# DeltaNet opening rebuilt: key Gram blocks of 32 columns, first convolution taps on ScalarE, gates and keys two units ahead, GpSimd's substitution a step later, heads split early

**Profiler page.** How to read it: one execution, slowest core, us unless ns; L and a number is a source line. 1 busy time by engine, 2 the same in 40 slices (tenths; PEclk the granted TensorE clock), 3 DMA queues, 4 the chain that set the end, 5 groups by cost and what they waited for, 6 DMA issues and landing times.

```text
span 2403.9 us, 31383 instructions
## 1 busy us (share of the span) xinstructions
PE 2289.0 (95%) x11126; PEld 1860.9 (77%) x11126; DVE 1299.1 (54%) x1587; ACT 957.5 (40%) x1321; POOL 431.4 (18%) x331
## 2 busy tenths in 40 slices
PE   8999998999999999999999997699999899999997
PEld 7888886788778888878888875577778777888885
DVE  5454436666364544365544358867766635554433
ACT  5232334555443233343233336254544533323332
POOL 2121102111121111011211021126311102121100
PEclk9999999999999999999999999899999999999999
DMA  5332332222223323323323322112222121332231
GB/s 162 101 94 87 91 104 65 84 70 72 77 70 97 104 84 90 98 79 105 103 89 86 96 82 64 62 53 62 63 79 62 53 88 61 105 98 94 84 97 64
DMA packets 68587, 203.15 MB, mean 85 GB/s; under 512 B 8320, under 2 KB 12544, under 8 KB 68512
## 3 DMA queue, kind: packets, MB, share of 16 engines
q1 hardware_dynamic: 68512, 202.13, 27.9%
HBM read 199.94 MB, written 2.16 MB: 84 GB/s over the span
## 4 chain that ended last, share of the span: by engine, by line
PE 88%; DVE 8%; ACT 3%; issue 1%; DMA 0%; SPq 0%; DVEq 0%; ACTq 0%
PE bank L1632 72%; PE bank L1840 8%; DVE resid L959 1%; DVE y L954 1%; DVE up L1145 1%; DVE h_lo L944 1%; PE bank L2001 1%; DVE attn L1227 1%; PE bank L1980 1%; DVE w_lo L940 1%; DVE gate L1145 1%; PE bank L1987 0%; PE bank L1801 0%; DVE gd_o L1208 0%; DVE sq L1205 0%
## 5 line engine op out<-in xcount | busy, mean ns | idle before, releaser
L940 DVE TENSOR_TENSOR w_lo<-raw,w_hi 128x1024 fp32r<-128x1024 f32 x405 | 587.3, 1467 | 478.4 <-ACT w_hi L520 478.3
L1632 PE MATMUL bank<-h_hi,w_hi 128*128 128x512 f32 x1760 | 702.2, 399 | 46.0 <-DVE h_lo L944 31.9
L1632 PE MATMUL bank<-h_hi,w_lo 128*128 128x512 f32 x1760 | 691.6, 393 | 0.0
L1632 PE MATMUL bank<-h_lo,w_hi 128*128 128x512 f32 x1696 | 665.5, 392 | 0.0
L520 ACT ACTIVATE w_hi<-raw 128x1024 fp32r<-128x1024 f32 x405 | 426.6, 1056 | 548.2 <-PE bank L1632 528.1
L1632 PEld LDWEIGHTS bank<-h_hi,w_hi 128*128 128x128 f32 x1760 | 334.8, 190 | 126.3 <-issue 33.2
L1632 PEld LDWEIGHTS bank<-h_hi,w_lo 128*128 128x128 f32 x1760 | 334.1, 190 | 71.4
L1632 PEld LDWEIGHTS bank<-h_lo,w_hi 128*128 128x128 f32 x1696 | 322.5, 190 | 69.0 <-issue 3.1
L1499 POOL TENSOR_TENSOR y<-y,up 128x512 f32<-128x512 f32 x88 | 173.9, 1976 | 746.0 <-DVE up L983 671.2
L1632 PE MATMUL bank<-act_hi,w_hi 128*128 128x512 f32 x704 | 277.4, 394 | 0.0
L1632 PE MATMUL bank<-act_hi,w_lo 128*128 128x512 f32 x704 | 276.0, 392 | 0.0
(11 more groups left out here) (266 smaller groups left out, 2306.1 us busy)
## 6 DMA issues: line engine op xcount, KB each, us to landing
raw<-in_ffn_in SPq DMA_DIRECT2D x172, 512.0 KB, 3.6
raw<-in_gd_in SPq DMA_DIRECT2D x49, 512.0 KB, 3.5
raw<-in_ffn_out SPq DMA_DIRECT2D x64, 384.0 KB, 3.1
raw<-in_ffn_out SPq DMA_DIRECT2D x64, 320.0 KB, 2.9
raw<-in_hg_in SPq DMA_DIRECT2D x32, 512.0 KB, 3.5
raw<-in_gd_out SPq DMA_DIRECT2D x16, 512.0 KB, 3.7
raw<-in_hg_out SPq DMA_DIRECT2D x8, 512.0 KB, 3.5
g_bc<-g_rows SPq DMA_DIRECT2D x8, 512.0 KB, 5.4
```

What stands on the lines that cost most here:

```text
L940: nc.vector.tensor_tensor(w_lo[:, r, :], raw[:, r, :], w_hi[:, r, :].bitcast(f32), ALU.subtract).then_inc(lo_split, 1)
L1632: ins = nc.tensor.matmul(dst, w, moving[ml][:, k, :], start=first and n == 0 and (wl, ml) == (0, 0), stop=last and n == len(ks) - 1 and wl ...
```

**Old kernel.**

- median of 3 runs: 2401.44 us (2400.67 to 2409.67)
- profiled execution: 2405.82 us, span 2403.9 us
- mean granted clock of TensorE: 0.981
- TensorE matmul busy: 2289.0 us (95%)
- VectorE busy: 1299.1 us (54%)
- ScalarE busy: 957.5 us (40%)
- GpSimd busy: 431.4 us (18%)

**Computes.**

```python
def _gated_deltanet(h, w_in, conv_w, a_log, dt_bias, norm_gain, w_out):
    proj = (h @ w_in).astype(jnp.float32)
    qkv = jax.nn.silu(_causal_conv(proj[..., :GD_QKV], conv_w.astype(jnp.float32)))   # 4 taps
    z = proj[..., GD_QKV:GD_QKV + GD_VAL]
    beta = jax.nn.sigmoid(proj[..., GD_QKV + GD_VAL:GD_QKV + GD_VAL + GD_V_HEADS])
    a = proj[..., GD_QKV + GD_VAL + GD_V_HEADS:]
    g = -jnp.exp(a_log.astype(jnp.float32)) * jax.nn.softplus(a + dt_bias)
    q = _l2norm(...) * (GD_DK ** -0.5); k = _l2norm(...); v = ...      # 8 q/k heads, 16 v heads
    G = jnp.cumsum(_to_chunks_scalar(g), axis=-1)
    gamma = jnp.exp(jnp.where(incl, G[..., :, None] - G[..., None, :], -jnp.inf))
    kk = jnp.einsum("bhnck,bhnsk->bhncs", k_c, k_c)
    a_mat = jnp.where(strict, kk * gamma * beta_c[..., :, None], 0.0)
    t_mat = lax.linalg.triangular_solve(a_mat + eye, eye, left_side=True, lower=True, unit_diagonal=True)
    u = t_mat @ (v_c * beta_c);  w = t_mat @ (k_c * beta_c * jnp.exp(G))
    ...
    def step(S, xs):
        v_new = un - wn @ S
        o = qn @ S + qkn @ v_new
        S = dn[..., None, None] * S + kn.T @ v_new
    o = _gated_rmsnorm(o, z, norm_gain)
    return o.reshape(B, T, GD_VAL).astype(h.dtype) @ w_out
```

**Change tried.**

- The Gram matrices for the lanes are made as 32x32 diagonal blocks in one bank (16 matmuls a key) instead of whole 128x128 products (4 a key) in four banks; one transpose of 128 partitions replaces four of 32. The first key's whole Gram matrix is then made on its own.
- Tap 0 of each convolution moves from VectorE to ScalarE, with two alternating input buffers; VectorE keeps taps 1 to 3.
- The order of the units: gates 0 and 1 and keys 4 and 5 are issued before step 1, keys 6 and 7 in step 1 and convolved in step 2. Units 10 and 11 move from step 1 to the opening.
- VectorE's substitution is cut in four parts, with drains, gates and weight splits between. The first heads' decays are made on ScalarE.
- The late lanes are filled at the end of step 2 and GpSimd substitutes columns 1 to 22 in its part of step 3, the rest after.
- Thirteen of the 16 heads are split during the last step, and the first tile of the output projection takes the heads in the order in which they are ready.

```diff
+        head_order = [*range(7), *range(8, 14), 14, 7, 15]
...
+                def first_tap(n, c):
+                    act.wait_ge(drained, n + 1)
+                    wait(act, qkv_silu, c - 1)
+                    nc.scalar.activation((gate, up)[c % 2][:], conv_in[:, c % 2, 0:TOK], ACT.Copy, scale=conv_w[:, c, 0:1]).then_inc(tapped, 1)
...
+                def first_decays():
+                    act.wait_ge(g_loaded, 16)
+                    act.wait_ge(ab_dve, 10)
+                    for e in range(2):
+                        h = head_row(0, e)
+                        for t in range(NT):
+                            ins = nc.scalar.activation(attn[:, e * NT + t, :], g_bc[:, e, t * P:(t + 1) * P], ACT.Relu,
+                                                       bias=tab[:, 5, t, h:h + 1], scale=-1.0)
+                        ins.then_inc(d_made, 1)
+
+                def first_diagonal():
+                    act.wait_ge(diag_ready, 2)
+                    act.wait_ge(masks_made, N_ZERO)
+                    for b in range(4):
+                        rows = slice(b * SUB, (b + 1) * SUB)
+                        src = diag[rows, 0, :, :].rearrange("p c (e h t) -> p e h t c", e=2, h=4)[:, :, 0, :, :]
+                        ins = copy(inv_t[rows, :, rows].rearrange("p (e t) c -> p e t c", e=2), src)
+                    ins.then_inc(base_ready, 1)
...
                     evict_p5(j)
-                    if g == 0:
+                    if g == 1:
                         key_root(6)
                         key_root(7)
...
                     part_of(n0 + 7)
                     values_by_token(j, 1)
-                    gate_silu_out(g, 0)
+                    if g == 0:
+                        key_tap(6)
...
+                def head_high(i):
+                    k = head_order[i]
+                    act.wait_ge(og_ready, 2 * (k % KD) + k // KD + 1)
+                    if i >= EARLY:
+                        act.wait_ge(unit_used, u0 + z_unit(GROUPS - 1, 1) + 1)
+                    copy(Highs()[:, k, :], gd_o[:, k, :]).then_inc(go_split, 1)
...
+                    head_high(EARLY)
+                    head_high(EARLY + 1)
+                    head_high(EARLY + 2)
...
                 nc.scalar.activation(tab[:, 4, :, :], bank[3][:, 0:NT * VH].rearrange("p (t h) -> p t h", h=VH), ACT.Exp).then_inc(ab_act, 1)
                 act.wait_ge(ab_dve, 12)
                 nc.scalar.activation(tab[:, 3, :, :], tab[:, 3, :, :], ACT.Exp).then_inc(ab_act, 1)
+                key_silu(2)
+                key_silu(3)
+                query_tap(0)
+                act.preload_act_table_set("natural_log_exp_and_others")
+                key_root(2)
+                key_root(3)
+                part_of(9)
+                lane_gamma(0)
+                first_decays()
+                gammas(0, -1.0)
+                row_gammas(0)
                 part_of(10)
                 query_silu(0)
                 query_square(0)
+                value_tap(0, 0)
+                value_tap(0, 1)
                 part_of(11)
                 act.preload_act_table_set("natural_log_exp_and_others")
                 query_root(0)
-                lane_gamma(1)
                 keys_by_token(0)
                 part_of(12)
+                first_diagonal()
+                evict_p5(0)
                 value_silu(0, 0)
-                evict_p5(0)
                 evict_t5(0)
-                values_by_token(0, 0)
                 evict_u5(0)
                 evict_p6(0)
+                values_by_token(0, 0)
+                evict_u6(0)
                 value_silu(0, 1)
-                evict_u6(0)
+                gate_silu_out(0, 0)
                 values_by_token(0, 1)
-                key_silu(4)
+                gate_silu_out(0, 1)
+                key_tap(4)
+                part_of(13)
+                part_of(14)
                 for j in range(1, GROUPS):
                     step(j)
                 last_step(GROUPS)
...
-                    wait(dve, conv_mac, 4 * c)
-                    TT(pre[:, TAPS - 1:TAPS - 1 + TOK], bank[unit_bank(n)][:], r, ALU.mult).then_inc(drained, 1)
-
-                def conv(n, c, taps=range(TAPS)):
+                    wait(dve, conv_mac, 3 * (c - 1))
...
+                def to_lanes(x):
+                    dve.wait_ge(kkd_made, 4 * (x + 1))
+                    wait(dve, diag_ready, 2 * x)
+                    src = bank[2][:].rearrange("p (n c) -> p c n", c=SUB)
+                    nc.vector.transpose(lane_t, src.unsqueeze(2).to_broadcast([P, SUB, 2, 4 * NT])).then_inc(lane_kk, 1)
+                    dve.wait_ge(lane_kk, x + 1)
                     dve.wait_ge(lane_exp, x + 1)
                     STT(out=lane_t, in0=lane_n[x], scalar=-1.0, in1=lane_t, op0=ALU.mult, op1=ALU.mult).then_inc(lane_ready, 1)
                     dve.wait_ge(lane_ready, 2 * x + 1)
                     nc.vector.memset(lane_diagonal, 1.0).then_inc(lane_ready, 1)
...
-                        lo(n0 + 2)
-                        residual(g, 2)
-                        value_decay(g, 2)
-                        key_drain(7)
-                        key(7, (0, 1))
-                        memory(g, 2)
-                        key(7, (2, 3))
-                        lo(n0 + 3)
-                        query_drain(j)
-                        query(j, (0,))
+                        key(6)
                     else:
                         gate_out(g - 1, 1)
                         memory(g, 0)
-                        if j == 4:
-                            from_lanes(1)
-                        lo(n0 + 3)
-                        residual(g, 1)
-                        if j == 2:
-                            to_lanes_second()
+                    lo(n0 + 3)
+                    residual(g, 1)
+                    if g > 1:
                         out_gate(g - 1, 1)
...
+                def head_low(i):
+                    k = head_order[i]
+                    dve.wait_ge(go_split, i + 1)
+                    TT(Lows()[:, k, :], gd_o[:, k, :], Highs()[:, k, :].bitcast(f32), ALU.subtract).then_inc(go_ready, 1)
 
...
-                query_drain(0)
-                query(0)
                 key_norm(0)
                 key_norm(1)
-                log_gamma(0, 0)
+                query(0)
+                value_drain(0, 0)
                 key_norm(2)
-                log_gamma(0, 1)
                 key_norm(3)
                 lo(9)
-                to_lanes_first()
-                substitute(range(1, SUB - 1))
+                to_lanes(0)
+                substitute(range(1, 7))
+                value_drain(0, 1)
+                lo(10)
+                substitute(range(7, 15))
+                gate_out(0, 0)
+                lo(11)
+                substitute(range(15, 23))
+                gate_out(0, 1)
+                substitute(range(23, SUB - 1))
                 from_lanes(0)
                 decayed_keys(0)
-                lo(10)
-                value_drain(0, 0)
                 value(0, 0)
                 query_norm(0)
-                value_drain(0, 1)
-                value(0, 1)
-                key_drain(4)
-                probs_out(0)
-                lo(11)
-                key(4)
                 dve.wait_ge(ab_act, 5)
                 TS(tab[:, 1, :, :], tab[:, 1, :, :], -1.0, None, ALU.mult).then_inc(ab_dve, 1)
+                value(0, 1)
+                probs_out(0)
                 lo(12)
+                key_drain(4)
...
+                lane_decays(0)
                 for n in range(GROUPS):
                     if n == 3:
-                        substitute(range(18, 23))
+                        substitute(range(1, 17))
                     assemble(n)
-                    if n == 2:
-                        substitute(range(8, 11))
+                    if n == 3:
+                        substitute(range(17, 23))
                     scaled_queries(n)
                     masked_probs(n)
                     if n == 1:
-                        substitute(range(1, 8))
-                    if n == 2:
-                        substitute(range(11, 18))
+                        lane_decays(1)
                     if n == 3:
                         substitute(range(23, SUB - 1))
 
...
+                def key_blocks(i):
                     pe.wait_ge(kn_ready, i + 1)
-                    pe.wait_ge(drained, 4)
...
+                    if i == 0:
+                        pe.wait_ge(drained, 3)
...
                     for t in range(NT):
-                        at_t = gd_o[:, i, t * P:(t + 1) * P]
...
+                            ins = MM(bank[2][b * SUB:(b + 1) * SUB, n * SUB:(n + 1) * SUB], at_b, at_b, start=True, stop=True)
                     ins.then_inc(kkd_made, 1)
 
                 def late_key_sum(i):
                     pe.wait_ge(k_squared, i + 1)
-                    if i < 6:
...
-                def step(j, each):
+                def step(j):
```

(123 more changed lines are left out.)

351 lines of the change are left out of this document (164 added, 187 removed).

**Effect.** About level: a run takes 0.26% less time than it did.

The changed kernel takes 2400.58 us (median of 20 runs, 2398.01 to 2403.84) against 2405.74 us for the kernel before in as many runs. The medians are 5 us apart, where 33 us were forecast; the ratio over all runs is 0.9974 with a 95% interval of 0.9964 to 0.9984.

What follows compares the result with a forecast made beforehand. TensorE was taken to bound most of the span, VectorE's serial substitution the opening. 22 + 5 + 8 - 2 = 33 us saved, from 2401.4 to 2368 us, range 2355 to 2384.

Steps and rivals of the forecast that it cites:

- 22 in step 1: Step 1, five projection units instead of seven: 71.6 us expected to become about 49.5, a steady step plus some stalls; 22 us saved.
- 5 in the opening: Opening before step 1, still bound by VectorE's chain: fewer transposes, decays and taps against inserted drains, gates and splits; 5 us won.
- 8 at the end: End of the kernel, where TensorE waits 7.3 us for split heads: thirteen heads split ahead give back 8 us.
- 2 against it: Smaller, more numerous key matmuls (guessed half a microsecond a key) and ScalarE-VectorE hand-offs for each convolution: 2 us lost.
- unlikely other side: Tap hand-offs delay drains in seven steps, level chain runs bare, GpSimd's batch delays a level: 39 us lost, 35 won, 2405 us.

**Why the prediction was wrong.**

The forecast was 33 us less, from 22 in step 1, 5 in the opening, 8 at the end and 2 against it. The measured change is 5 us less (2405.74 to 2400.58 us, ratio 0.9974). The main cause is one operation of each step, the first convolution tap of the first value, that waited at the head of ScalarE's queue: with it back on VectorE the kernel took 2383.54 us.

**The step that failed: the hand-offs between ScalarE and VectorE, put at 2 us together with the smaller key matmuls, from no row.** The share of the key matmuls was not measured. ScalarE works through its queue in order: in every step it came to the first value's tap before VectorE had drained that value, and sat idle for 2.2 us in a steady step, 4.5 in step 3 and 6.1 in step 4, with the table load and the output norm's roots behind it. The norm came later, the query's sum on TensorE waited 16.6 us in all instead of 4.9, and a steady step went from 47.0 to 48.8 us. With this tap back on VectorE and all else as changed the kernel took 2383.54 us; with the tap still on ScalarE but behind the roots, and VectorE's output norm ahead of that convolution's other taps, 2381.56 us; the kernel before with only this tap moved took 2428.63 us against 2406.22 for the kernel before beside it. So this hand-off was worth 17 to 19 of the 28 us by which the gain fell short. The forecast had named tap hand-offs that delay drains, at 3 us in each of seven steps, as its unlikely other side. The size was near; but it was the table load and the roots that were delayed and not the drains. It should have asked what stands behind the tap in ScalarE's queue and when VectorE has the tap's input. Both could be read from the timeline of the kernel before: the table load began right behind the query's square, and the decays before the value's drain took 3.5 us.

The Trainium skill states the rule in "TensorE: Matmul & The Clock Gate", section "Architectural detail: the array is 16× 32×32, not 1× 128×128": the queues of ScalarE and VectorE are strictly first in, first out. The trace agrees: the table load, which needs no data, did not start until the tap had run (1777.37 us, after a tap from 1776.62 that had waited 2.21 us). The Trainium skill, "Perfetto Trace Analysis", section "Optimizing Scalar/DVE Operations", holds that work may go from VectorE to ScalarE if VectorE is saturated; it was not, with 33.7 us busy in a step of 47.0 in the kernel before.

**The clock, which the forecast left out for the steps.** After TensorE's waits of 3.1, 4.0 and 4.8 us in steps 1, 3 and 4 of the changed kernel its granted clock was at or near the lower of its two levels, 1.2 GHz (0.50 of 2.4 GHz). Step 4, after (stretch, length, busy us and instructions of TensorE, its weight loads, VectorE, ScalarE, GpSimd, then granted clock and DMA):

```profile
1728.00:1732.00 4.00, 0.84 (x1) 0.50 (x2) 2.44 (x5) 4.00 (x8) 0.00 (x0) 0.85 0.00 0
1732.00:1736.00 4.00, 4.00 (x38) 2.42 (x37) 2.79 (x4) 3.09 (x6) 0.55 (x1) 0.50 0.14 29
1736.00:1740.00 4.00, 4.00 (x32) 3.07 (x31) 2.81 (x3) 3.68 (x5) 1.98 (x2) 0.79 0.38 146
```

Here the query's sum took 2.05 us where a steady step has 1.10. From 1530 to 1740 us the mean clock was 0.98 before, 0.94 after and 0.97 with the tap back on VectorE; before:

```profile
1530.00:1740.00 210.00, 198.29 (x1370) 158.04 (x1370) 154.87 (x256) 109.76 (x195) 73.80 (x91) 0.98 0.21 64
```

By length times missing clock that is 4, 13 and 6 us. So, as an estimate, up to 6 us of the 17 regained are clock kept by shorter waits; some of the low clock falls into the waits themselves, where it costs nothing.

**The opening: won 7.7 us where 5 were forecast.** The first state update came at 1529.5 us and not at 1537.2. TensorE fills the stretch of 25 us in which it had done nothing with projection units. Two executions of the same opening code can differ by nearly that much (see the last section), so the agreement in size is partly luck.

**Step 1: won 11 us where 22 were forecast.** From its first state update to the next step's it took 60.2 us, not 49.5, against 71.4 before. The forecast took it for a steady step with some stalls. It has a steady step's number of matmuls (338 against 335), but TensorE was idle for 7.2 us of it (0.6 in a steady step of the kernel before) and busy for 53.0 (46.4), at a granted clock of 0.92. The idle time is four waits: 1.8 us for the first decayed values, 0.8 for a residual, 1.6 for the output norm and 3.1 for the eviction of level p5. That eviction stands on ScalarE behind the roots of keys 4 and 5, which step 1 keeps. Moving these roots behind it gave 2401.85 us, no gain, as the wait moved to the value transposes. With the first value's tap back on VectorE the opening and the steps up to the copy of the transposed keys in step 2 won 21.5 us and not 18.7. How much of step 1 is these keys' own work stays open.

**Steps 2 to 4.** Even with the tap back on VectorE they took 2.7, 1.7 and 4.0 us longer than before, 8 us together, which the forecast did not have. GpSimd's gathered substitution is part of it: left out of the changed kernel it gave 6 us (2394.52 us); 2.4 of them are VectorE's eight decays in step 3, which ran beside it in 6.00 us and without it in 3.55. The two transposes that bring the solved blocks back from the lanes, now ahead of step 4's decays, are another; put back to their old place they gave step 4 its 5 us but took as much from the stretch before, and the median stayed at 2399.76 us. How the late keys (4 to 7) and the transposes share the rest was not separated.

**The end: right.** The wait of 7.3 us for the split heads is gone, 100 matmuls run in the 23 us from 1917 where 60 ran, and from step 7's copy of the keys to the FFN the changed kernel takes 6.9 us less, 9.9 with the tap back on VectorE, against 8 forecast.

**What to carry to other kernels.**

Before an operation moves to another engine's queue, look up in the timeline what stands behind it there and when its input will be ready: what it costs is the idle time it puts ahead of its successors, not its own duration. Place it, and what depends on it, behind whatever the bottleneck engine is waiting for, in both queues; here the two orders together were worth 19 us. A wait of the bottleneck engine has to be priced with the clock it may lose after it, and a gain won in one stage has to be followed through the stages behind it, step by step, before it is summed.

**What the runs showed of the hardware.**

- VectorE's operations with scalars from SBUF slow down beside GpSimd's two-operand work. Single decays took 274 ns at the least and 1396 ns at the most in step 3 (median 762); without the batch the median is 274, and one beside GpSimd's assembly of the blocks still took 1395. The Trainium skill, "SBUF — State Buffer", section "SBUF: two separate sides", tells of a port pair that VectorE and GpSimd share: a GpSimd operation, or a VectorE operation of a kind that needs the pair, holds it for its whole instruction while the other waits. Single operations that stretch to five times their length agree with it; no run here shows the port itself, nor that these decays are of that kind.
- Much the same wait in the same step was followed by different spells of low clock in two executions, of kernels that do not differ up to there. Around the wait of 4.0 us in step 3 the changed kernel's granted clock was below 0.97 in two windows of 4 us:

```profile
1672.00:1676.00 4.00, 1.45 (x7) 0.86 (x5) 2.29 (x4) 3.92 (x6) 3.61 (x6) 1.00 0.00 0
1676.00:1680.00 4.00, 2.54 (x24) 1.07 (x26) 4.00 (x6) 3.77 (x6) 3.40 (x6) 0.53 0.00 0
1680.00:1684.00 4.00, 4.00 (x38) 3.03 (x33) 2.63 (x4) 3.05 (x6) 2.25 (x2) 0.62 0.37 130
```

  With the transposes of step 4 moved it was in four (0.73, 0.50, 0.50, 0.56). By length times missing clock the two spells are 3.4 and 6.8 us, so, as an estimate, a step moves by some 3 us between executions, which blurs effects of that size.
- The opening differs in the same way. Five executions with the same opening code reached the copy of the transposed keys in step 1 at 1549.6 to 1552.0 us, a sixth at 1545.2. From 1500 to 1530 us the granted clock was 0.68 to 0.72 in the five and 0.83 in the sixth.
